# Another order of loads and first jobs, and a mixer's projections as one sequence

### What does this kernel compute?

```python
sc, sc_ctx = silu(c), silu(c_ctx)
for l in range(2):                                      # D = 1024, 256 tokens in x and in ctx
    sh1, s1, g1, sh2, s2, g2 = split(sc @ w_mod[l] + b_mod[l], 6)          # w_mod[l]: 1024 x 6144
    csh1, cs1, cg1, csh2, cs2, cg2 = split(sc_ctx @ w_mod[l] + b_mod[l], 6)
    hc = rms(h_ctx) * (1 + cs1) + csh1
    hx = rms(x) * (1 + s1) + sh1
    q, k, v, u = split_cols(hx @ w_in[l])               # w_in[l]: 1024 x 1792: 512, 128, 128, 1024 columns
    qc, kc, vc, uc = split_cols(hc @ w_in[l])           # in layer 1 only kc and vc
    q, k = rope(rms(q) * q_gain), rope(rms(k) * k_gain)
    o_attn = attend(q, [kc, k], [vc, v])
    o_conv = silu(layer_norm(conv31(u[:512] * sigmoid(u[512:]))))
    x = x + g1 * (concat(rms(o_attn), rms(o_conv)) @ w_o[l])
    x = x + g2 * peer(rms(x) * (1 + s2) + sh2)          # 16 of 16384 experts for each of 8 heads
    # layer 0: the same for h_ctx
x = second_block(rms(x) * final_g)                      # swiglu, attention beside a state space, swiglu
```

### What does the change do?

The eight first jobs are now the four scales and then the four shifts of layer 0; the adding of 1 is folded into the scales' own addition. x is loaded by SyncE ahead of the jobs, six jobs come before the first block of `w_in`, two behind it. The modulation takes each scale and shift as it arrives, and the last two shift jobs lie among the first products. A mixer's QK, KV and GATES pieces form one sequence with three weight buffers (0, 1 and 4), in both layers; the transposes of v move into the gates. The host lays the weights out in HBM by block, so that a block's row on one partition is contiguous: 8 KB for 256 columns instead of 8 pieces of 1 KB.

```diff
-JOBS = [(kind, m) for kind, n in (("mod0", 48), ("mod1", 48), ("ada", 48)) for m in range(0, n, 2)]
-FIRST_JOBS, EARLY_JOBS = 8, 3
+SCALES, SHIFTS = [[("mod0", m) for m in range(a, a + 8, 2)] for a in (8, 0)]
+JOBS = SCALES + SHIFTS + [(kind, m) for kind, n in (("mod0", 48), ("mod1", 48), ("ada", 48)) for m in range(0, n, 2)
+                          if kind != "mod0" or m >= 16]
...
@@ sync_program
-    def columns(name, weights, c0, cols=256):
-        src = weights.rearrange("(k p) m -> p k m", p=128)[:, :, c0:c0 + cols]
-        load(name, src, src.shape[1] * cols)
+    def columns(name, weights, c0):
+        src = weights[c0 // 256]
+        load(name, src, src.shape[1])
...
     def mixer(l):
         for c0 in QK + KV + GATES:
+            if l == 0 and c0 == 0:
+                jobs(6)
             columns(("W", ("in", l), c0), A["w_in"][l], c0)
-            if l == 1 and c0 == 0:
-                jobs(GAP)
+            if c0 == 0:
+                jobs(GAP if l == 1 else 2)
...
-    jobs(FIRST_JOBS)
+    e.dma_start(M.XT, A["xT"]).then_inc(M.x_in.after(("x",)), 16)
...
@@ tensor_program
-    def together(first, T, HR, low):
+    def together(first, T, HR, low, beside=lambda k: None):
...
         for k in range(8):
+            beside(k)
             w.wait_ge(dve, low(k))
...
         if l == 0:
-            mods(FIRST_JOBS - EARLY_JOBS - 2)
+            mods(1)
             roots(("mix", l), b.rstd, 512, ("g", ("mix", l), 7))
-            mods(2, flush=True)
+            mods(0, flush=True)
+            for _ in SCALES[1:] + SHIFTS[:2]:
+                mods(1, flush=True)
...
-        project(("in", l), QK, 1792, Tq, HR, ready, reader, n_first=2)
-        project(("in", l), KV, 1792, 512, HR, ready, reader)
-        w.wait_ge(act, ("pj", ("in", l), 5))
-        o = bank(("vt", l), (act, ("vt", l)))
-        transposes(o, [b.vT[:, 128 * c:128 * c + 128] for c in range(4)]).then_inc(pe.after(("vt", l)), 1)
+        def shifts(k):
+            if l == 0 and 1 <= k <= 4:
+                mods(k % 2, flush=k % 2 == 0)
...
-        project(("in", l), GATES, 1792, Tq, HR, ready, reader, turning)
+        project(("in", l), QK + KV + GATES, 1792, Tq, HR, ready, reader, turning, n_first=2, beside=shifts,
+                size=lambda m: 512 if m in (4, 5) else Tq)
...
-    mods(EARLY_JOBS)
...
@@ scalar_program
         def first():
-            first_weights(("in", l), QK, 1792, (0, 1), 2)
+            first_weights(("in", l), QK, 1792, (0, 1, 4), 2)
+
+        def shifted(k):
+            if k in (1, 3):
+                mods(1)
+            w.wait_ge(dve, ("mod", len(SCALES) + k // 2))
...
-        project(("in", l), QK, 1792, take, (0, 1), 2)
-        project(("in", l), KV, 1792, take, (0, 1))
...
-        project(("in", l), GATES, 1792, take_u, (0, 1))
+        project(("in", l), QK + KV + GATES, 1792, take_u, (0, 1, 4), 2)
...
-    e.dma_start(M.XT, A["xT"].rearrange("(k p) t -> p k t", p=128)).then_inc(M.x_in.after(("x",)), 16)
...
@@ vector_program
-        tt(dst, o, bias, AD, ("mod", k))
+        if JOBS[k] in SCALES:
+            stt(dst, o, 1.0, bias, AD, AD, ("mod", k))
+        else:
+            tt(dst, o, bias, AD, ("mod", k))
...
+        def job(k):
+            if k % 2 == 0:
+                mods(1, flush=True)
+                last()
+
+        def shifted(k):
+            if k in (0, 3, 5):
+                mods(2 if k == 0 else 1, flush=True)
+                last()
+            if k == 0:
+                first_weights(("in", l), QK, 1792, 2)
+
+        if l == 0:
+            modulated(("mix", l), BOTH, 512, gain, shift, b.rstd, HR, scaled=job, shifted=shifted, lag=8)
...
@@ kernel (the host's layout; the same for w_ada, peer_wq, w_o, w_out and the feed-forwards)
+    def blocks(w, cols=256):
+        k, m = w.shape[0] // 128, w.shape[1] // cols
+        return w.reshape(k, 128, m, cols).transpose(2, 1, 0, 3).reshape(m, 128, k * cols)
...
-        "w_in": np.stack([in_cols(w) for w in I["w_in"]]),
+        "w_in": np.stack([blocks(in_cols(w)) for w in I["w_in"]]),
```

More of the change, by code:

```diff
@@ L564, in mixer @@
         for c0 in QK + KV + GATES:
+            if l == 0 and c0 == 0:
+                jobs(6)
             columns(("W", ("in", l), c0), A["w_in"][l], c0)
-            if l == 1 and c0 == 0:
-                jobs(GAP)
+            if c0 == 0:
+                jobs(GAP if l == 1 else 2)
         jobs(sum(SIDE_JOBS[l]))
-        src = A["w_o"][l].rearrange("(h k p) m -> h p k m", h=2, p=128)
         for h in range(2):
             for c in range(2):
-                load(("Wo", l, h, c), src[h][:, :, 512 * c:512 * c + 512], 2048)
+                load(("Wo", l, h, c), A["w_o"][l, h, c], 2048)
                 if h == c == 0:
@@ L596, in feed_forward @@
         for m in range(8):
-            src = A[f"w{n}_down"].rearrange("(k p) m -> p k m", p=128)
+            src = A[f"w{n}_down"][m]
             for q in range(3 if n == 2 else 0):
                 kn = DOWN[q][2]
-                load(("down", n, m, q), src[:, 8 * q:8 * q + kn, 128 * m:128 * m + 128], 128 * kn)
+                load(("down", n, m, q), src[:, 1024 * q:1024 * q + 128 * kn], 128 * kn)
             for kh in range(2 if n == 1 else 0):
-                load(("down", n, m, kh), src[:, 11 * kh:11 * kh + 11, 128 * m:128 * m + 128], 1408)
-    jobs(FIRST_JOBS)
+                load(("down", n, m, kh), src[:, 1408 * kh:1408 * kh + 1408], 1408)
+    e.dma_start(M.XT, A["xT"]).then_inc(M.x_in.after(("x",)), 16)
     for l in range(2):
@@ L611, in sync_program @@
     load(("alibi",), A["alibi"], 2048)
-    src = A["w_out"].rearrange("(h k p) m -> h p k m", h=2, p=128)
     for c in range(2):
-        load(("Wo2", 0, c), src[0][:, :, 512 * c:512 * c + 512], 2048)
+        load(("Wo2", 0, c), A["w_out"][0, c], 2048)
     for mh in range(2):
@@ L617, in sync_program @@
     for c in range(2):
-        load(("Wo2", 1, c), src[1][:, :, 512 * c:512 * c + 512], 2048)
+        load(("Wo2", 1, c), A["w_out"][1, c], 2048)
     feed_forward(2)
@@ L731, in together, with project @@
                     ins.then_inc(pe.after(label, ("used", name)), 1)
-    def project(tag, order, width, T, HR, low, reader, then=lambda m: None, n_first=0):
+    def project(tag, order, width, T, HR, low, reader, then=lambda m: None, n_first=0, beside=lambda k: None,
+                size=None):
         made = chunks(order, width)
         if n_first:
-            together([(("pj", tag, m), ("w", tag, m), reader(m)) for m, _, _ in made[:n_first]], T, HR, low)
+            together([(("pj", tag, m), ("w", tag, m), reader(m)) for m, _, _ in made[:n_first]], T, HR, low, beside)
             for m, _, _ in made[:n_first]:
@@ L744, in project @@
             v = M.tile(name)
-            ins = products(o[:, 0:T], M.three(lambda s, k: v[s][:, k, :], lambda s, k: HR[:, s, k, 0:T], range(8)))
+            n = T if size is None else size(m)
+            ins = products(o[:, 0:n], M.three(lambda s, k: v[s][:, k, :], lambda s, k: HR[:, s, k, 0:n], range(8)))
             ins.then_inc(pe.after(("pj", tag, m), ("used", name)), 1)
@@ L844, in reader @@
             return (act, ("sig", l, m)) if m >= 10 else (dve, ("glu", l, m))
-        project(("in", l), QK, 1792, Tq, HR, ready, reader, n_first=2)
-        project(("in", l), KV, 1792, 512, HR, ready, reader)
-        w.wait_ge(act, ("pj", ("in", l), 5))
-        o = bank(("vt", l), (act, ("vt", l)))
-        transposes(o, [b.vT[:, 128 * c:128 * c + 128] for c in range(4)]).then_inc(pe.after(("vt", l)), 1)
+        def shifts(k):
+            if l == 0 and 1 <= k <= 4:
+                mods(k % 2, flush=k % 2 == 0)
         step = [0]
         def turning(m):
+            if m < 6:
+                return
             n = step[0]
             step[0] += 1
+            if n == 1:
+                w.wait_ge(act, ("pj", ("in", l), 5))
+                o = bank(("vt", l), (act, ("vt", l)))
+                transposes(o, [b.vT[:, 128 * c:128 * c + 128] for c in range(4)]).then_inc(pe.after(("vt", l)), 1)
             if 0 <= n - 1 < 5:
@@ L1339, in root_table, with modulated @@
         tables_loaded[0] += 1
-        e.activation(M.scrap[:, n:n + 1], M.c("eps")[:, 0:1], ACT.Sqrt).then_inc(act.after(), 1)
-    def modulated(tag, streams, T, shift, rstd, HR, ready, first=lambda: None, gap=lambda: None):
+        e.activation(M.scrap[:, n:n + 1], M.SC[:, 7, 31:32], ACT.Sqrt).then_inc(act.after(), 1)
+    def modulated(tag, streams, T, shift, rstd, HR, ready, first=lambda: None, gap=lambda: None, shifted=lambda k: None):
+        root_table()
         w.wait_ge(M.x_in, ("x",))
+        squares(tag, 8, lambda k: M.XT[:, k, 0:T], lambda k: M.ACC[:, k, 0:T], ready, first)
         w.wait_ge(M.con_in, ("con",))
-        root_table()
-        squares(tag, 8, lambda k: M.XT[:, k, 0:T], lambda k: M.ACC[:, k, 0:T], ready, first)
         root(tag, rstd[:, 0:T], 1024, T, ready(7))
@@ L1349, in modulated @@
         for k in range(8):
+            shifted(k)
```

(57 more changed lines are left out.)

### What did one profiled run look like?

One profiled execution on the slowest core, in us unless ns is written; L12 is line 12 of the kernel. 1 busy time (PEld: TensorE's weight loads), 2 busy tenths in 40 slices (PEclk: granted clock), 3 DMA queues, 4 the chain that ended last, 5 costly groups with the idle time before them and its releaser, 6 DMA issues.

```text
span 3189.4 us, 48983 instructions
## 1 busy us (share of the span) xinstructions
PE 2958.3 (93%) x19188; PEld 2629.5 (82%) x19188; DVE 2437.6 (76%) x4916; ACT 1536.3 (48%) x2909; POOL 955.1 (30%) x835
## 2 busy tenths in 40 slices
PE   6998999999998999999878999899999899888898
PEld 4656799999998888888755899888999899755898
DVE  2596588898887788888768778897999866578653
ACT  3465335738465333333434556595555542233443
POOL 0000156665665344434000024444766200000000
PEclk9999999999999999999989999999999999967899
DMA  7295348979789999999437578899999767401444
GB/s 228 78 320 168 133 164 315 349 246 332 263 319 360 359 357 362 368 372 361 134 122 250 188 271 296 307 350 345 394 400 400 294 232 235 148 33 64 143 143 134
DMA packets 352934, 824.41 MB, mean 258 GB/s; under 512 B 20256, under 2 KB 216384, under 8 KB 332608
## 3 DMA queue, kind: packets, MB, share of 16 engines
q1 hardware_dynamic: 257216, 469.79, 42.4%
q0 software_dynamic: 93120, 347.17, 29.8%
q10 hardware_dynamic: 2368, 4.32, 0.4%
HBM read 747.76 MB, written 73.40 MB: 257 GB/s over the span
## 4 chain that ended last, share of the span: by engine, by line
PE 64%; DVE 23%; DMA 6%; ACT 4%; issue 2%; POOL 0%; DVEq 0%; SPq 0%; ACTq 0%; POOLq 0%
PE ps L1058 16%; PE ps L977 16%; PE ps L650 12%; DVE fr L1877 5%; DVE area L1885 5%; DMA ring<-in_peer_v 4%; PE ps L1037 4%; DVE area L1877 4%; PE ps L1146 2%; PE ps L728 2%; PE ps L1138 2%; PE ps L906 2%; ACT fr L1302 1%; PE ps L952 1%; DVE acc L1877 1%
## 5 line engine op out<-in xcount | busy, mean ns | idle before, releaser
L1877 DVE TENSOR_TENSOR fr<-ring,fr 128x1024 fp32r<-128x1024 f32 x641 | 780.3, 1220 | 457.0 <-ACT fr L1302 453.2
L1302 ACT CAST fr<-ring 128x1024 fp32r<-128x1024 f32 x677 | 704.5, 1046 | 568.2 <-PE ps L1058 324.6
L977 PE MATMUL ps<-fr 128*128 128x384 f32 (+1 forms) x4784 | 846.7, 330 | 22.3 <-DVE fr L1877 22.3
L977 PEld LDWEIGHTS ps<-fr 128*128 128x128 f32 x4784 | 785.6, 191 | 27.6 <-DVE fr L1877 26.5
L1058 PE MATMUL ps<-fr 128*128 128x512 f32 x2304 | 525.0, 390 | 5.6 <-DVE fr L1877 5.6
L1058 PEld LDWEIGHTS ps<-fr 128*128 128x128 f32 x2304 | 434.1, 188 | 96.4 <-ACT area L1634 5.9
L650 PE MATMUL ps<-fr 128*128 128x256 f32 (+1 forms) x2928 | 415.4, 304 | 26.2 <-DVE fr L1877 26.2
L650 PEld LDWEIGHTS ps<-fr 128*128 128x128 f32 x2928 | 389.0, 193 | 52.3 <-DVE fr L1877 32.4
L2767 POOL DMA_INDIRECT plain<-in_peer_v,area x192 | 293.0, 1526 | 260.5 <-DVE area L1885 169.7
L1083 PE MATMUL ps<-fr 128*128 128x384 f32 x1024 | 298.6, 363 | 11.4 <-DVE fr L1877 10.1
L2799 POOL DMA_DIRECT2D g_scratch<-area x224 | 127.5, 569 | 509.1 <-ACT area L1634 488.8
(11 more groups left out here) (233 smaller groups left out, 3903.5 us busy)
## 6 DMA issues: line engine op xcount, KB each, us to landing
ring<-in_peer_uT SPq DMA_DIRECT2D x128, 1024.0 KB
ring<-in_peer_v SPq DMA_DIRECT2D x128, 1024.0 KB
ring<-in_w_mod SPq DMA_DIRECT2D x48, 1024.0 KB
w_scratch<-acc POOLq DMA_DIRECT2D x36, 1024.0 KB
g_scratch<-area POOLq DMA_DIRECT2D x128, 192.0 KB
area<-g_scratch POOLq DMA_DIRECT2D x64, 384.0 KB
area<-w_scratch POOLq DMA_DIRECT2D x16, 1536.0 KB
ring<-in_w_ada SPq DMA_DIRECT2D x24, 1024.0 KB
```

What stands on the lines that cost most here:

```text
L977: ins = e.matmul(o[:, 0:width], pairs[m][0], pairs[m][1], start=(m == 0), stop=(l == 0 and m == last), skip_group_check=l == 1)
L1302: e.copy(hi, x).then_inc(act.after(("high", name)), 1)
L1877: return e.tensor_tensor(o, a, b, op).then_inc(dve.after(*labels), 1)
```

### How long did it take before?

| | |
|---|---|
| median of 3 runs | 3207.37 us (3201.28 to 3211.69) |
| profiled execution, its own time | 3191.31 us |
| its span | 3189.4 us |
| mean granted clock | 0.962 of full speed |
| busy: PE, PEld | 2958.3 us (93%), 2629.5 us (82%) |
| busy: DVE, ACT, POOL | 2437.6 us (76%), 1536.3 us (48%), 955.1 us (30%) |
| HBM over the span | 257 GB/s |
| first 40 us: PE busy, moved | 20.24 us, 323 GB/s |

### What was expected?

Loads were taken to bound the opening, TensorE's chain of products and waits for split weights the projections. The terms 10.5 + 8 + 1 + 8 + 2, about 29 us, taken as 27, gave 3180 us, range 3162 to 3195.

### What happened to the run time?

Change in run time: -1.1%.

| | before | after |
|---|---|---|
| median | 3208.77 us (3201.28 to 3211.69, 4 runs) | 3166.72 us (3165.41 to 3171.41, 4 runs) |
| ratio | | 0.9886, 95% interval 0.9872 to 0.9900 |
| span of the profiled execution | 3189.4 us | 3163.5 us |
| mean granted clock | 0.962 | 0.958 |
| HBM over the span | 257 GB/s | 260 GB/s |

The kernel is 1.1% faster by the ratio, which is 36.6 us on 3208.77; the medians lie 42.1 us apart (1.3%). The two profiled executions lie only 25.9 us apart, because the one of before took 3191.31 us, less than any of its timed runs. So the traces are compared stage by stage here, and the totals by ratios and medians.

A forecast was written before the change was run, and what follows sets the result against it.

The forecast's parts named there:

- largest term: The opening, up to the end of the first products: 10 to 11 us gained, counted as 10.5 in the sum.
- The opening: Loads bound it; first products start near 34 us and end near 50 instead of 60.6: 10 to 11 us gained.
- The first mixer behind the opening: Idle times of 1.77, 2.88, 2.88 us and two short gaps around the transposes go, 8 us; gates 1 us.
- The six gates behind: First mixer, gates after the removed waits: still paced by TensorE and the reciprocals, 1 us gained.
- The second mixer: Its projections: waits of 2.09, 2.66 and 2.88 us go, 7 us, and perhaps 1 us among the gates.
- the waits alone: Second mixer's projections: idle times of 2.09, 2.66 and 2.88 us go, 7 us gained.
- The other gates: Second mixer, among the gates, where VectorE sets the pace: perhaps 1 us gained.
- The layout: Weights as 8 KB rows load faster, but feed-forwards keep TensorE near full, little waiting on the path: 2 us.
- The other side: Slower outcome, about 3222 us: first products at the lower clock and turning work delayed; chance of slower 0.03.
- first products at the lower clock: Opening: TensorE, idle longer between jobs, runs its first products at the lower clock; part of the 3222 us case.
- turning work on VectorE delayed by the longer sequence: Mixer projections: the longer sequence delays VectorE's turning work; part of the 3222 us case.

### Why was the prediction right in its total and wrong in its largest term?

The measured time, 3166.72 us, lay inside the predicted range of 3162 to 3195 us, 13 us under the predicted 3180. That the total fell there is in good part luck: the gain came from other places than the sum said, and the errors had opposite signs.

**The main cause** of the measured gain is that each mixer's projections, three groups before (QK, KV and GATES), became one sequence. Put into the kernel before by itself (one sequence, three weight buffers, and the transposes of v moved with it), this part took 3170.71 us beside 3205.83, ratio 0.9894 (0.9863 to 0.9925). Taken out of the changed kernel by itself, it cost 34.2 us by the medians (3200.93 against 3166.72 us) and about 30 by the ratios to the kernel before (0.9978 and 0.9886). Before, ScalarE's program had the eviction of a group's last piece (128 columns of `w_in`) ahead of the cast of the next group's first weight, so TensorE waited for eviction, cast and subtraction, 2.7 to 2.9 us each time. With one sequence the cast stands ahead of that eviction. With the groups joined but on the two old buffers the changed kernel took 3178.38 us, so the third buffer gives 11.7 us and the joining the larger part, about two thirds of the 34 us by the medians and three fifths by the ratios.

**The opening: forecast 10 to 11 us, measured none that can be told from zero.** This is the step that failed. The prediction took the loads as the bound of the opening, put the first products near 34 us and their end near 50. They started at 39.18 and ended at 61.4 us, against 60.6 before. The load rate wasn't what it had wrong: by the slices of the DMA view 10.9 MB had moved by 29.75 us, where it had 10.5 MB in 30. The loads weren't the bound. Already in the kernel before, the chain of waits holds one load only, up to 18.15 us. What the prediction had skipped is what a job (256 columns of `w_mod`) is: a product, a copy by ScalarE, a product and an addition by VectorE, one after the other. It also skipped the start. The constants that the squares' sums need landed only at 13.9 us, and TensorE did nothing until then. From there the chain holds no load: squares, roots, six jobs one by one, 1.04 us for a row product in the earlier ones and 1.9 us in the last two, VectorE's modulation between the fourth and the fifth (1.67 us), and its subtractions ahead of the first products (3.2 us). The stage of the first products then took 22.2 us instead of 12.7. Two jobs interleaved are about 3.6 us of it (the prediction had 3), two waits of 2.2 and 2.3 us come from ScalarE's copy for the job standing ahead of the next chunk of the modulation, and the products on the weight were slower, 14.9 us in sum instead of 12.7. With these two jobs put ahead of the products instead, the first products started at 47.35 us and ended at 60.65: the four shift jobs then took 3.36 us each in front. Two kernels with the new layout and without the sequence, which differ by the opening alone, took 3200.93 us (new) and 3201.62 us (old); with layout and sequence but the old opening the kernel took 3160.32 us, less than the 3166.72 of the whole change (the intervals of their ratios overlap).

**The first mixer behind the opening: forecast 9 us, measured about 14,** from 87.0 to 72.8 us between the end of the first products and the attention. The waits of 1.77, 2.88 and 2.88 us were read rightly, and went. Missed was that products get faster without them: pieces 2 to 7 were 35.15 us of matmuls before (11.18, 11.18, 12.79) and are 32.80 after, and their whole stretch, from the start of piece 2, shrank from 42.2 to 32.8 us. The six gates behind gave 2.9 us more (43.0 to 40.2), where 1 was forecast.

**The second mixer: forecast 8 us, measured 17.0,** from 77.95 to 60.96 us between its first products and its attention. Up to piece 7 it is 12.3 us (45.7 to 33.4), where the waits alone were put at 7. The matmuls of pieces 2 to 7 shrank from 26.30 to 22.67 us: the KV pair (12.79 us) had run at a granted clock of 0.87 and the first gates (7.50 us) at 0.77, and all six pieces run at 1.00 after. The other gates gave 4.7 us (32.3 to 27.6), where 1 was forecast on the ground that VectorE sets the pace there. With two buffers this mixer took 65.93 us, so 5.0 of the 17.0 need the third buffer, which the prediction hadn't separated.

In the first mixer the granted clock was 1.00 in the second and third pair of pieces before and 0.87 in the fourth, which followed a wait of 0.68 us, the short transposes and a wait of 2.88 us. Over the stretch from 60 to 150 us it was 0.98 before and 1.00 after, and 0.96 with the sequence undone. The Trainium skill (TensorE: Matmul & The Clock Gate, "Loop structure matters more than you think") says that a long DMA wait ahead of every matmul makes the array go cold, and sets matmuls that follow back to back against it. These rows agree in direction, though the waits here were for VectorE and under 3 us each. The prediction should have added the slower products to the waits.

**The layout: forecast 2 us, measured 7.4** (3201.62 beside 3209.05 us, ratio 0.9976, 0.9959 to 0.9992). ScalarE's waits for the up weights in the feed-forwards fell from 32.0 to 19.1 us. The first products started 3.7 us earlier (44.32 against 47.98 us), but the first attention only 0.6 us (147.00 against 147.64). The size was too small; where the 7.4 us arise isn't shown, since the traced execution of the kernel before (3191.31 us) was quicker than that of this kernel (3205.05 us).

**The other side** of the forecast, about 3222 us, had two conditions. The first, first products at the lower clock, came about: the first six matmuls on the weight took 2.93 us at a granted clock of 0.50, the last 24 took 5.70. It cost about 2 us in these products and 2.5 in the last two of the six jobs (3.36 us each instead of 2.1), so it took a part of the opening's gain and not all of it. The second, turning work on VectorE delayed by the longer sequence, did not: with the sequence alone the first attention started 13.1 us earlier (134.51 against 147.64).

The errors: some 10 us too much for the opening, 5 too little for the first mixer, 9 for the second and 5 for the layout. The parts taken singly are 34.0 us (sequence) and 7.7 us (layout) by the ratios, against 36.6 for the whole change; by the medians 35.1 and 7.4, against 42.1. Neither count leaves room for 10 us of the opening.

### What carries over to other kernels?

Where a loop over groups ends with an eviction and the next loop begins with preparing its operands, the in-order engine between them makes one wait at each border: join the loops so that the preparation stands ahead of the last eviction, and count with such a wait also the slower products behind it. Before the gain of an earlier load is counted, follow one item through all engines that handle it: when the items form a chain from engine to engine, the chain's step times their number can set the end, and the load only its start, as in this opening. Two changes that lie side by side need one run each alone, as a total inside the range proves no term of the sum.

### What did the runs show of the hardware?

With only the layout changed, from pieces of 1 KB to one contiguous row of 8 KB per partition, the second to sixth slice of 4.25 us moved 416 to 447 GB/s instead of 348 to 391. The Trainium skill (DMA: Bandwidth & Descriptors, "Specifications") gives about 358 GB/s as the limit of HBM for one core and 435 GB/s as that of the fabric. The measured slices lie above the first figure and around the second, one of them above it too, so with one core at work the first figure was no limit here.

A job is a row product, a wait of 0.5 us for ScalarE's copy, and four small matmuls. Whether TensorE ran such a stretch at the lower or the upper of its two levels (1.2 and 2.4 GHz) differed. After the whole change three jobs in a row had row products of 1.04 us, and behind a wait of 2.04 us the next two had 1.9 us. In the run with all shift jobs ahead, the last scale job and the four shift jobs had row products of 1.91 us, the granted clock was 0.50 from 24.8 to 43.8 us, and it came back only among the products on the split weight (0.50 until 50 us, 1.00 from 53 us).

Two kernels with the same opening and layout, which differ only by the sequence behind, showed either level for the same jobs: row products of 1.07 us from 27.3 us on in one, and 1.93 us until 36 us in the other, with the first products at 44.32 and 48.33 us. A single trace of such an opening is good to about 4 us only. At the start of a trace the recorded clock is no guide: in the second of these two it reads 1.00 from 24.8 to 43.8 us, where three of five row products took 1.93 us.
